# The branch gates' projections as seven block products, with token sums on GpSimd

## The chip, the cores and the metric

The kernel runs on one core of a Trainium2 chip. All data are float32. The metric is the device time of one execution in microseconds (us); the median of three runs before the change is 4063.82 us.

The engines are named as in the profile: PE is TensorE (matrix products), PEld its weight loads, DVE is VectorE, ACT is ScalarE, POOL is GpSimd, SP is SyncE, which here only issues DMAs. Each engine works through its own queue in order, and waits at a semaphore until the engine or DMA it depends on has counted it up.

## What is computed

Two transformer-like blocks run one after the other over 2048 tokens of width 1024 (and 256 context tokens in the first). The first block normalises its input to `u`, projects it, runs two recurrent mixers (branches a and b, four heads of 128 each) in two directions, and merges them. The part that matters here is the output of a branch:

```python
def rms_norm_gated(o, gain, gate):
    o = o * lax.rsqrt(jnp.mean(o * o, axis=-1, keepdims=True) + RMS_EPS) * gain
    return o.reshape(*o.shape[:-2], -1) * jax.nn.silu(gate)
```

`o` is the sum of the mixer's two directions, and `gate` is a projection of `u`: 2048 tokens by 512 features for each branch, 1024 features in both together. After it come the merge gates, another projection of the same `u` (to 2 x 1024 features) through a sigmoid.

## The kernel before

The phases follow one another, each in a block of five engine queues; a phase's first instruction on an engine comes after all engines have ended the phase before.

`phase_branch_gates` (from L1536) is the phase that changes most. `uT` holds `u` turned: eight slices of 128 features (`KT`) by 256 context tokens and 2048 tokens. The mixers' results lie in HBM as 32 groups of 512 columns (`ALL`, 16 for each branch), one array for each direction.

- The products (L1614): eight feature blocks `f` by four token blocks `b` of 512 (`BANK`), 32 in all, each the sum of eight matmuls of 128x128 by 128x512. A float32 matmul stands in the trace as two records. PSUM has eight banks; these use banks 0 to 3.
- The norm chain of output group `i`, which runs beside them. SP loads the two directions into `o[:, i % 4]` and `other[:, i % 2]` (`outputs`, L1590), once group i - 4 has been transposed and group i - 2 added. DVE's `norm(x)` does in this order: the sum of group x (L1668), the sum of squares of group x - 1 (L1672) with its small steps (L1674, L1677), and the scaling of group x - 2 (L1681). ACT squares (L1634) and takes roots (L1637). PE then transposes the scaled group (L1622, four transposes) in banks 4 to 7, and ACT copies it to `yT` with the gain (`turn`, L1649). PE does two groups after each of the product blocks 1 to 16, so that the second half of the phase is products alone.
- ACT applies Silu to each product block (L1660), and DVE multiplies it into `yT` (L1689). SP saves half of `yT` to HBM (L1604), and loads the next weights.

POOL has nothing to do in this phase but to clear semaphores.

`phase_merge_gates` (from L1705) makes its projection already in seven block products for eight. For a pair of 128-feature blocks of the output and a pair of 512-token blocks it forms sums of weight blocks on POOL (S, L1769 to L1774) and sums of token blocks on DVE (t1 to t4, L1833 to L1842), makes seven products `m1 m2 m6 m7 m5 m3 m4` of four matmuls each (L1787), and combines them on DVE out of PSUM (L1853 to L1869). `WM` holds its first weights, loaded in the phase before.

Of the kernel before, what the change touches and what calls it, by code (L numbers as in the profile page):

```python
# [14 lines left out]
ALU = mybir.AluOpType  # L15
# [3 lines left out]
P = 128  # L19
BANK = 512  # L20
DM = 1024
KT = DM // P
# [1512 lines left out]

def phase_branch_gates(chip, uT, w_in, so, a_norm_g, b_norm_g, yT, y_d, y_saved, wg_saved, WM, wm_saved):  # L1536

    nc, bank = chip.nc, chip.bank
    NF = 2 * HEADS
    NB = LATENT_BLOCKS  # L1540
    GC = BANK // P
    NG = NLC // GC
    ALL = 2 * NG
    with ExitStack() as st:
        sb = lambda n, s: st.enter_context(nc.sbuf_tensor("gates_" + n, s, F32))
        sem = lambda n: chip.semaphore("gates_" + n)
        W = [uT[:, :, s * P:(s + 1) * P] for s in range(2)]
# [4 lines left out]
        silu = sb("silu", [P, 2, SEQ])  # L1552
# [4 lines left out]
        T = Stages(sem("pe_stage"), " ".join(f"proj{b}" for b in range(NB)))  # L1557
        TT = Stages(sem("pe_turned"), "turned")
        A = Stages(sem("act_stage"), " ".join(f"silu{b}" for b in range(NB)))
        AQ, AR = Stages(sem("act_squares"), "sq"), Stages(sem("act_roots"), "rinv")  # L1560
        AT = Stages(sem("act_turned"), "turned")
        DS = Stages(sem("dve_sums"), "sum")
        DI = Stages(sem("dve_norms"), "ss eps inv")
        DO = Stages(sem("dve_scaled"), "o")
        DY = Stages(sem("dve_y"), " ".join(f"y{b}" for b in range(NB)))
        block = st.enter_context(nc.Block())
        group = lambda i: (i // NG, i % NG)
        turned = lambda B: (2 * B - 2, 2 * B - 1) if 1 <= B <= ALL // 2 else ()
# [4 lines left out]

        @block.sync
        def _(sp):
            def weights(f):
                if f >= 2:
                    sp.wait_ge(T.sem, T.at(f - 2, f"proj{NB - 1}"))
                base = C_AGATE if f < HEADS else C_BGATE - HD
                sp.dma_start(W[f % 2], w_in[:, base + f * P:base + (f + 1) * P].rearrange("(k p) n -> p k n", p=P)  # L1580
                             ).then_inc(w_loaded[f % 2], 16)
# [9 lines left out]
            for br, g in enumerate((a_norm_g, b_norm_g)):  # L1591
                sp.dma_start(gain[:, br:br + 1], g[0].rearrange("(p a) -> p a", a=1)).then_inc(gain_loaded, 16)
            outputs(0)
            outputs(1)
            for B in range(NF * NB):
                for i in (2 * B + 2, 2 * B + 3):
                    if i < ALL:
                        outputs(i)
                if B % NB == NB - 1 and B // NB + 2 < NF:
                    weights(B // NB + 2)  # L1600
            sp.dma_start(WM[:], w_in[:, C_MERGE:C_MERGE + 2 * P].rearrange("(k p) n -> p k n", p=P)).then_inc(wm_saved, 16)
            for f in range(NF):
                sp.wait_ge(DY.sem, DY.at(f, f"y{NB - 1}"))
                sp.dma_start(y_d[f], yT[:, f, PAIR:SEQ]).then_inc(y_saved[f // HEADS], 16)  # L1604

        @block.tensor
        def _(pe):
            for f in range(NF):
                pe.wait_ge(w_loaded[f % 2], f // 2 * 16 + 16)
                for b in range(NB):  # L1610
                    if f:
                        pe.wait_ge(A.sem, A.at(f - 1, f"silu{b}"))
# [3 lines left out]
                    mm.then_inc(T(f"proj{b}"), 1)  # L1616
                    for i in turned(f * NB + b):
                        pe.wait_ge(DO.sem, DO.at(i, "o"))
                        if i >= 4:
                            pe.wait_ge(AT.sem, AT.at(i - 4, "turned"))  # L1620
                        for c in range(GC):
                            tr = pe.transpose(bank[:, 4 + i % 4, c * P:(c + 1) * P], o[:, i % 4, c, :], chip.ident[:])  # L1622
                        tr.then_inc(TT("turned"), 1)

        @block.scalar
        def _(act):
# [12 lines left out]
            def turn(i):  # L1639
                br, n = group(i)  # L1640
                act.wait_ge(TT.sem, TT.at(i, "turned"))
                b = bank[:, 4 + i % 4, :].rearrange("p (c h t) -> p h c t", h=HEADS, t=C)
# [7 lines left out]
            for f in range(NF):  # L1650
                for b in range(NB):
                    B = f * NB + b
                    for i in (2 * B, 2 * B + 1):
                        norm(i)
                    for i in turned(B):
                        turn(i)
                    act.wait_ge(T.sem, T.at(f, f"proj{b}"))
                    if f >= 2:
                        act.wait_ge(DY.sem, DY.at(f - 2, f"y{b}"))
                    act.activation(silu[:, f % 2, b * BANK:(b + 1) * BANK], bank[:, b, :], ACT.Silu  # L1660
                                   ).then_inc(A(f"silu{b}"), 1)

        @block.vector
        def _(dve):
# [25 lines left out]
            early = {8: 0, 10: 1, 14: 2}  # L1690
            for B in range(ALL // 2 + 1):
                for i in (2 * B, 2 * B + 1):
                    norm(i)
                if B in early:
                    gate(early[B])
            for f in range(3, NF):
                gate(f)


PAIR = 2 * BANK  # L1700
PRODUCTS = "m1 m2 m6 m7 m5 m3 m4".split()
EARLY = "m1 m2 m6 m5 m3 m7 m4".split()


def phase_merge_gates(chip, uT, w_in, yT, y_d, y_saved, w_a_out, w_b_out, sig_d, WM, wm_saved):  # L1705
# [7 lines left out]
    with ExitStack() as st:  # L1713
        sb = lambda n, s: st.enter_context(nc.sbuf_tensor("merge_" + n, s, F32))
        sem = lambda n: chip.semaphore("merge_" + n)
        W = [WM, sb("W1", [P, KT, 2 * P])]
# [3 lines left out]
        kept = sb("kept", [P, BANK])  # L1720
        w_loaded = [wm_saved, sem("w_loaded1")]
# [7 lines left out]
        DT = Stages(sem("dve_tokens"), "t1 t2 t3 t4")  # L1729
# [10 lines left out]
        def _(sp):  # L1740
            def weights(q):
                g, br, j = where(q)
                if q >= 2:
                    sp.wait_ge(T.sem, T.at(q - 2, "m4"))
                c = C_MERGE + br * DM + j * 2 * P
                sp.dma_start(W[q % 2][:], w_in[:, c:c + 2 * P].rearrange("(k p) n -> p k n", p=P)).then_inc(w_loaded[q % 2], 16)
            weights(1)
            for br, w in enumerate((w_a_out, w_b_out)):
                sp.dma_start(uT[:, br * HEADS:(br + 1) * HEADS, 0:2 * P], w[:, 0:2 * P].rearrange("(k p) n -> p k n", p=P)
                             ).then_inc(wy_loaded, 16)  # L1750
            for q in range(2, STEPS):
                weights(q)
                if q == HALF + 1:
# [8 lines left out]
        def _(pool):  # L1762
            for q in range(STEPS):
                s = q % 2
# [3 lines left out]
                w11, w12, w21, w22 = W[s][:, LO, 0:P], W[s][:, HI, 0:P], W[s][:, LO, P:2 * P], W[s][:, HI, P:2 * P]  # L1768
# [8 lines left out]
        def _(pe):  # L1777
            for q in range(STEPS):
                g, s = where(q)[0], q % 2
# [11 lines left out]
                w11, w12, s3, w22 = W[s][:, LO, 0:P], W[s][:, HI, 0:P], W[s][:, LO, P:2 * P], W[s][:, HI, P:2 * P]  # L1791
# [6 lines left out]
                pe.wait_ge(DT.sem, DT.at(g, "t3"))  # L1798
                product("m7", s3, u(0, 1))
                product("m5", S[:, s, 0], t(0))  # L1800
# [27 lines left out]
        def _(dve):  # L1828
            def sums(g):
                u11, u12, u21, u22 = (uT[:, h, tokens(g, n)] for h in (LO, HI) for n in range(2))  # L1830
                t1, t2 = spare(2 * g), spare(2 * g + 1)
                dve.wait_ge(y_saved[g], 16 * HEADS)
                dve.tensor_tensor(t1, two(u12), two(u11), ALU.subtract).then_inc(DT("t1"), 1)  # L1833
                dve.wait_ge(DT.sem, DT.at(g, "t1"))
                dve.tensor_tensor(t2, two(u22), t1, ALU.subtract).then_inc(DT("t2"), 1)
                dve.tensor_tensor(u12, u22, u12, ALU.subtract).then_inc(DT("t3"), 1)
# [1863 lines left out]
```

## Time and profile before

| | us |
|---|---|
| median of 3 runs (lowest to highest) | 4063.82 (4062.06 to 4066.95) |
| profiled execution, span | 4063.8 |
| branch gates, first product to the first product of the merge gates | 243.55 (1499.49 to 1743.04) |
| merge gates, start of the first to start of the last matmul | 391.1 (1743.0 to 2134.1) |
| PE busy, share of the span | 3824.9 (94%) |

A timeline row gives the start, the duration, the engine, the line and operation, what is written from what, how many, and in brackets how long the engine stood idle before and what released it. Several instructions in a row of one form are merged into one row; the duration then runs from the first start to the last end. The end of a PE row is modelled and reaches some 0.2 us past the start of what follows, so steps of PE are best read from start to start.

### The profile page before, as it was taken

The page shows a single profiled execution, that of the slowest core. Times are in us where ns is not written, and L with a number is a line of the kernel's source. Part 1 is how long each engine was busy: PE and PEld are TensorE (multiplying, and loading weights), DVE is VectorE, ACT ScalarE, POOL GpSimd, SP SyncE. Part 2 cuts the span into 40 slices and gives each one's busy share as a digit, 9 for nine tenths or more (in the row PEclk, how much of TensorE's full clock was granted, in tenths as well). Part 3 has the DMA queues.
Part 4 walks back from the last instruction along what each step waited for, and adds up shares of the span by engine and source line. Part 5 has one row for each costly group of instructions (what it writes and reads, how often), then busy time and mean ns, then how long its engine had stood idle before and what let it go on. Part 6 is the DMA issues. An engine that isn't in the chain of part 4 may idle for free. (4 is left out here: it accounts for less than half of the span.)

```text
span 4063.8 us, 48829 instructions
## 1 busy us (share of the span) xinstructions
PE 3824.9 (94%) x18971; PEld 1965.7 (48%) x18971; DVE 2106.0 (52%) x3541; ACT 1296.0 (32%) x2539; POOL 724.8 (18%) x660
## 2 busy tenths in 40 slices
PE   6999899999799989999999989898989999999998
PEld 3444354444677764444444434344544355555443
DVE  6688327643566655122227767523545443443378
ACT  3333132563455547111110001111321355555400
POOL 0000010000666640022113332222200000000032
PEclk8999999999999999999999999999989999999999
DMA  5122673566655444122325633321111100000133
GB/s 189 49 50 47 107 160 100 116 133 115 183 173 172 165 132 149 64 80 91 124 73 176 207 113 126 111 91 42 42 45 34 30 1 8 8 1 6 55 127 109
DMA packets 590153, 386.33 MB, mean 95 GB/s; under 512 B 412020, under 2 KB 525784, under 8 KB 586980
## 3 DMA queue, kind: packets, MB, share of 16 engines
q1 hardware_dynamic: 573059, 315.57, 28.2%
q0 software_dynamic: 10336, 42.47, 2.9%
q10 hardware_dynamic: 6528, 25.17, 1.5%
q8 instruction: 152, 2.49, 0.3%
q14 instruction: 78, 0.63, 0.1%
HBM read 252.59 MB, written 130.55 MB: 94 GB/s over the span
## 5 line engine op out<-in xcount | busy, mean ns | idle before, releaser
L632 PE MATMUL bank<-uT,front_W 128*128 128x512 f32 (+1 forms) x1216 | 487.8, 562 | 4.6 <-ACT front_b_ L839 4.6
L564 PE MATMUL bank<-uT,front_W 128*128 128x512 f32 (+1 forms) x896 | 362.4, 562 | 0.0
L632 PEld LDWEIGHTS bank<-uT,front_W 128*128 128x128 f32 x1216 | 231.9, 192 | 252.0 <-issue 245.7
L564 PEld LDWEIGHTS bank<-uT,front_W 128*128 128x128 f32 x896 | 169.7, 190 | 182.4 <-issue 179.1
L3220 PE MATMUL bank<-kT,attn_qT 96*128 96x512 f32 (+3 forms) x640 | 250.1, 543 | 7.4 <-ACT kT L3271 6.8
L1614 PE MATMUL bank<-uT 128*128 128x512 f32 x512 | 224.3, 596 | 4.3 <-PEq L1183 4.3
L3293 ACT ACTIVATE attn_pT<-bank 128x512 f32<-128x512 f32 (+1 forms) x288 | 157.6, 574 | 124.7 <-PE bank L3235 123.2
L3220 PEld LDWEIGHTS bank<-kT,attn_qT 96*128 96x128 f32 x640 | 114.6, 191 | 132.0 <-issue 76.3
L1313 POOL TENSOR_TENSOR scan_U<-scan_U,gla_w 128x512 f32<-128x512 f32 x144 | 146.9, 1041 | 168.5 <-DVE scan_U L1501 168.5
L3248 PE MATMUL bank<-attn_pT,uT 128*64 128x256 f32 (+1 forms) x1152 | 168.8, 388 | 6.4 <-ACT attn_pT L3293 6.4
L3335 DVE TENSOR_SCALAR_CACHE_REDUCE attn_sc_big<-bank 128x512 f32<-128x512 f32 (+1 forms) x208 | 125.9, 627 | 74.4 <-PE bank L3220 72.5
L3354 DVE TENSOR_TENSOR uT<-bank,attn_spread 128x256 f32<-128x256 f32 x32 | 13.6, 425 | 288.0 <-ACT attn_spread L3301 288.0
L1614 PEld LDWEIGHTS bank<-uT 128*128 128x128 f32 x512 | 96.5, 191 | 119.8 <-issue 119.8
L1303 POOL TENSOR_TENSOR scan_SP<-scan_S,eGl 128x512 f32<-128x512 f32 x144 | 146.9, 1041 | 19.5 <-DVE scan_S L1520 13.1
L3443 POOL TENSOR_TENSOR out_S<-uT,out_b 128x512 f32<-128x512 f32 x8 | 13.1, 1637 | 692.8 <-DVE uT L3523 692.8
L1009 DVE RECIPROCAL front_q<-front_q 128x2048 f32<-128x2048 f32 (+1 forms) x8 | 110.0, 13753 | 47.5 <-ACT front_q L786 47.5
L3280 ACT ACTIVATE attn_sc_big<-attn_sc_big,attn_top 128x1920 f32<-128x1920 f32 (+3 forms) x64 | 104.3, 1629 | 94.8 <-DVE attn_top L3347 94.8
L3235 PE MATMUL bank<-ident,attn_sc_big 128*128 128x128 f32 x800 | 126.4, 286 | 1.2 <-ACT attn_sc_big L3280 1.2
L1520 DVE TENSOR_TENSOR scan_S<-scan_SP,bank 128x512 f32<-128x512 f32 x144 | 92.5, 685 | 63.2 <-PE bank L1395 63.2
L1001 DVE SCALAR_TENSOR_TENSOR front_work<-front_work,front_taps 128x2308 f32<-128x2308 f32 (+1 forms) x48 | 121.6, 2533 | 1.7
L1787 PE MATMUL bank<-yT,merge_S 128*128 128x512 f32 x256 | 117.8, 604 | 4.0 <-POOL merge_S L1774 4.0
L1820 ACT ACTIVATE merge_r<-merge_r 128x1024 f32<-128x1024 f32 x32 | 33.7, 1052 | 269.3 <-DVE merge_r L1867 266.9
(546 smaller groups left out, 7006.2 us busy)
## 6 DMA issues: line engine op xcount, KB each, us to landing
scan_gq<-gla_asks_keys_values SPq DMA_DIRECT2D x36, 768.0 KB, 7.6
scan_dq<-delta_qkv SPq DMA_DIRECT2D x32, 768.0 KB, 6.2
merge_gates<-merge_r ACTq DMA_DIRECT2D x16, 1024.0 KB
uT<-merge_gates SPq DMA_DIRECT2D x16, 1024.0 KB, 8.6
gla_asks_keys_values<-front_a SPq DMA_DIRECT2D x14, 1152.0 KB, 11.2
front_W<-in_w_in SPq DMA_DIRECT2D x28, 512.0 KB, 10.6
delta_qkv<-front_b_ SPq DMA_DIRECT2D x8, 1152.0 KB, 9.9
gla_asks_keys_values<-front_b_ SPq DMA_DIRECT2D x8, 1152.0 KB, 17.8
```

The costliest lines, as they stand in the source:

```text
L564: m = pe.matmul(bank[:, conv_bank(f, b), 0:n], W[:, f % 2, k, :], uT[:, k, t0:t0 + n], start=(k == 0), stop=(k == KT - 1))
L632: mm = pe.matmul(bank[:, b, 0:n], W[:, s, k, :], uT[:, k, t0:t0 + n], start=(k == 0), stop=(k == KT - 1))
L1001: dve.scalar_tensor_tensor(out=acc[:, lo:WIDE], in0=raw[:, f % 2, lo + t:t + WIDE], scalar=tap[:, t:t + 1], in1=acc[:, lo:WIDE], op0=ALU.m ...
L1303: nc.gpsimd.tensor_tensor(SP[d][:], S[d][:], bcast(gl, 2, P), ALU.mult).then_inc(GS(f"SP{d}"), 1)
L1313: nc.gpsimd.tensor_tensor(U[d][:], U[d][:], bcast(w, 2, P), ALU.mult).then_inc(GU(f"U{d}"), 1)
L1614: mm = pe.matmul(bank[:, b, :], W[f % 2][:, k, :], uT[:, k, CTX + b * BANK:CTX + (b + 1) * BANK], start=(k == 0), stop=(k == KT - 1))
L1787: mm = pe.matmul(bank[:, spot(q, name), :], left[:, k, :], right(k), start=(k == 0), stop=(k == H - 1))
L3220: pe.matmul(bank[:, SC0 + ring[name] % NS, 0:hi - lo], qT[:, e, i * P:(i + 1) * P], kT[0:QK, e, lo:hi], start=True, stop=True).then_inc(TS ...
L3235: m = pe.transpose(bank[:, TB0 + n % NTB, (2 * e + r) * P:(2 * e + r + 1) * P], tile_of(p, e, r)[:, c * P:(c + 1) * P], chip.ident[:])
L3248: m = pe.matmul(bank[e * DV:(e + 1) * DV, ob, r0:2 * P], vall[:, c, h * DV:(h + 1) * DV], pT[:, n % NTB, e, r0:2 * P], start=(c == 0), sto ...
L3293: act.activation(pT[:, n % NTB, :, r0:2 * P], bank[:, TB0 + n % NTB, :].rearrange("p (e t) -> p e t", e=2)[:, :, r0:2 * P], ACT.Copy).then ...
L3335: m = dve.tensor_scalar(t[:, g * BANK:g * BANK + w], bk[:, 0:w], SCALE, None, ALU.mult, ALU.max, accum_out=mx[:, s, u, plain:plain + 1])
```

## The change

In `phase_branch_gates` the 32 product blocks become 8 units of seven products, each of four matmuls on half of the features: 56 products, 224 matmuls for 256. A unit `v` is a pair of feature blocks (weights pair `p = v // 2`) by one half `g` of the tokens, in the order 0, 1, 1, 0, 0, 1, 1, 0. The step number `x` counts products, 7 to a unit.

- POOL forms the weight sums s1 to s4 (128x512) of each pair, and the token sums (128x2048) T2 of every unit but the first, T1 of every odd unit, T4 of every unit. T4 lies in T2's place. T2 of unit v waits for the product m4 of unit v - 1, T4 for m6 of its own unit.
- DVE forms t3 (128x2048, in place in `uT`), T2 and T1 of unit 0 at the start of the phase, and t3 of the other half in step 2. t3 stays in `uT`, where the merge gates use it: their sum t3 goes, and t1 and t2 are formed from it.
- DVE combines each product out of PSUM (seven instructions of 128x512 a unit; m5 gives two, m1 none); ACT keeps a copy of m1. Silu and the product with `yT` are made once for a unit, on 128x1024 (two) and 128x2048.
- One group is transposed after each product from step 3 to step 34, in banks 6 and 7; the products use banks 0 to 5.
- DVE takes `norm(x)` in step x, before the combining of product x. In step 15 it takes norm(15) to norm(17), and then gated(0), which waits for the turning of group 15.
- `WM` holds weights of this phase (pairs 1 and 3); the merge gates' first weights go to `uT`'s context columns, after unit 5.

The core of the diff:

```diff
+        W = [uT[:, :, 0:2 * P], WM[:]]
+        S = sb("S", [P, 3, H, P])
+        T1, T2 = sb("T1", [P, H, BANK]), sb("T2", [P, H, BANK])
+        T4 = T2
         @block.gpsimd
         def _(pool):
             nc.clear_and_free_semaphores(chip.ended)
+            def weights(p):
...
+                    pool.wait_ge(w_loaded[p % 2], (32, 32, 48)[p - 1])
+                    pool.wait_ge(T.sem, T.at(2 * p - 1, "m5"))
+                pool.tensor_tensor(S[:, 0], w21, w22, ALU.add).then_inc(GW("s1"), 1)
...
+            weights(0)
+            for v in range(UNITS):
+                g = half_of(v)
+                if v and v % 2 == 0:
+                    weights(v // 2)
+                if v:
+                    if v == 1:
+                        pool.wait_ge(DT.sem, DT.at(0, "other"))
+                    pool.wait_ge(T.sem, T.at(v - 1, "m4"))
+                    pool.tensor_tensor(T2[:], u(g, LO, 1), u(g, LO, 0), ALU.add).then_inc(G2("t2"), 1)
+                    pool.wait_ge(G2.sem, G2.at(v - 1, "t2"))
+                if v % 2:
+                    pool.tensor_tensor(T1[:], u(g, HI, 1), T2[:], ALU.subtract).then_inc(G1("t1"), 1)
...
+                pool.wait_ge(T.sem, T.at(v, "m6"))
+                pool.tensor_tensor(T4[:], u(g, HI, 0), T2[:], ALU.subtract).then_inc(G4("t4"), 1)
         @block.tensor
         def _(pe):
-            for f in range(NF):
-                pe.wait_ge(w_loaded[f % 2], f // 2 * 16 + 16)
-                for b in range(NB):
...
-                    for k in range(KT):
-                        mm = pe.matmul(bank[:, b, :], W[f % 2][:, k, :], uT[:, k, CTX + b * BANK:CTX + (b + 1) * BANK],
-                                       start=(k == 0), stop=(k == KT - 1))
...
+            def product(v, name, left, right):
+                x = 7 * v + PRODUCTS.index(name)
+                if x >= 6:
+                    reader, value = taken[PRODUCTS[(x - 6) % 7]]
+                    pe.wait_ge(reader.sem, reader.at((x - 6) // 7, value))
+                for k in range(H):
+                    mm = pe.matmul(bank[:, spot(v, name), :], left[:, k, :], right[:, k, :], start=(k == 0), stop=(k == H - 1))
+                mm.then_inc(T(name), 1)
+                if 0 <= x - 3 < ALL:
+                    turned(x - 3)
...
+                product(v, "m1", w11, u(g, LO, 0))
+                product(v, "m2", w12, u(g, HI, 0))
+                pe.wait_ge(GW.sem, GW.at(p, "s3"))
...
+                    pe.wait_ge(G2.sem, G2.at(v - 1, "t2"))
...
+                product(v, "m6", S[:, 1], T2)
+                product(v, "m7", s3, u(g, LO, 1))
...
+                product(v, "m5", S[:, 0], T1)
+                pe.wait_ge(GW.sem, GW.at(p, "s4"))
+                product(v, "m3", S[:, 2], u(g, HI, 1))
+                pe.wait_ge(G4.sem, G4.at(v, "t4"))
+                product(v, "m4", w22, T4)
         @block.vector
         def _(dve):
+            def gated(v):
+                p, g = v // 2, half_of(v)
+                dve.wait_ge(AT.sem, AT.at(NG * (p // (PAIRS // 2) + 1) - 1, "turned"))
+                dve.wait_ge(AS.sem, AS.at(v, "silu1"))
+                y = yT[:, 2 * p:2 * p + 2, g * PAIR:(g + 1) * PAIR]
+                dve.tensor_tensor(y, y, r[:, v % 2], ALU.mult).then_inc(DY("y"), 1)
...
+            dve.tensor_tensor(u(0, LO, 1), u(0, HI, 1), u(0, LO, 1), ALU.subtract).then_inc(DT("t3"), 1)
+            dve.wait_ge(DT.sem, DT.at(0, "t3"))
+            dve.tensor_tensor(T2[:], u(0, LO, 1), u(0, LO, 0), ALU.add).then_inc(DT("t2"), 1)
+            dve.wait_ge(DT.sem, DT.at(0, "t2"))
+            dve.tensor_tensor(T1[:], u(0, HI, 1), T2[:], ALU.subtract).then_inc(DT("t1"), 1)
...
+            for x in range(STEPS):
+                v, i = divmod(x, 7)
+                norms(x + 1)
+                if x == 2:
+                    dve.tensor_tensor(u(1, LO, 1), u(1, HI, 1), u(1, LO, 1), ALU.subtract).then_inc(DT("other"), 1)
+                if x == 2 * 7 + 1:
+                    norms(NG + 2)
+                    gated(0)
+                combine(v, PRODUCTS[i])
+                if x == 2 * 7 + 4:
+                    gated(1)
+                if v >= 3 and i == 2:
+                    gated(v - 1)
+            gated(UNITS - 1)
```

In `phase_merge_gates` the weights of step 0 are read from `uT`'s context columns, DVE's sums are t2 and t1 (two instructions for three, then t4 as before), and the product m7 reads t3 in place.

## Rows read from the trace of the kernel before

**Rows 1.** Busy time of the engines, page, part 1.

```profile
PE 3824.9 (94%) x18971; PEld 1965.7 (48%) x18971; DVE 2106.0 (52%) x3541; ACT 1296.0 (32%) x2539; POOL 724.8 (18%) x660
```

**Rows 2.** Windows: span, busy PE, PEld, DVE, ACT, POOL (counts), PEclk, DMA, GB/s.

```profile
1499.50:1637.70 138.20, 134.81 (x400) 65.33 (x401) 79.53 (x176) 103.42 (x144) 0.00 (x0) 0.99 0.44 137
1637.70:1741.00 103.30, 103.19 (x242) 45.44 (x240) 10.78 (x16) 12.16 (x19) 0.00 (x0) 1.00 0.16 56
```

**Rows 3.** Timeline, PE: product blocks and transposes of the branch gates.

```profile
1499.49 15.67 PE L1614 MATMUL bank<-uT 128*128 128x512 f32 x32 [4.26 <-PEq L1183]
...
1524.19 7.03 PE L1614 MATMUL bank<-uT 128*128 128x512 f32 x16
1531.06 1.04 PE L1622 MATMUL bank<-ident,gates_o 128*128 128x128 f32 x8
1531.94 7.03 PE L1614 MATMUL bank<-uT 128*128 128x512 f32 x16
...
1637.72 103.17 PE L1614 MATMUL bank<-uT 128*128 128x512 f32 x240
```

**Rows 4.** Timeline, all engines: end of the branch gates, start of the merge gates.

```profile
1740.92 0.60 ACT L1660 ACTIVATE gates_silu<-bank 128x512 f32<-128x512 f32 x1 [6.27 <-PE bank L1614]
1741.55 0.69 DVE L1689 TENSOR_TENSOR yT<-yT,gates_silu 128x512 f32<-128x512 f32 x1 [6.17 <-ACT gates_silu L1660]
...
1743.02 1.26 POOL L1769 TENSOR_TENSOR merge_S<-WM 128x512 f32<-128x512 f32 x1 [244.87 <-POOLq L1544]
1743.04 3.40 DVE L1833 TENSOR_TENSOR yT<-uT 128x2048 f32<-128x2048 f32 x1 [0.79 <-PEq L1544]
...
1744.36 3.19 POOL L1771 TENSOR_TENSOR merge_S<-merge_S,WM 128x512 f32<-128x512 f32 x1
```

**Rows 5.** Timeline, DVE and POOL: sums of 128x2048 side by side.

```profile
3859.02 2.29 DVE L3592 TENSOR_TENSOR out_WT<-uT,out_WT 128x2048 f32<-128x2048 f32 x1 [0.35 <-DMA uT<-in_w_out]
3859.12 6.55 POOL L3454 TENSOR_TENSOR uT<-uT 128x2048 f32<-128x2048 f32 x1 [3.62 <-DMA uT<-in_w_out]
...
3861.42 6.41 DVE L3595 TENSOR_TENSOR out_WT<-uT,out_WT 128x2048 f32<-128x2048 f32 x1
```

**Rows 6.** Groups, POOL: a sum of 128x2048 with DVE on PSUM beside it.

```profile
L2198 POOL TENSOR_TENSOR yT<-yT 128x2048 f32<-128x2048 f32 x1 | 4.5, 4513 | 0.0
```

**Rows 7.** Timeline: a POOL sum, and DVE reading PSUM beside it.

```profile
1880.23 1.27 POOL L1772 TENSOR_TENSOR WM<-WM 128x512 f32<-128x512 f32 x1
...
1880.68 0.69 DVE L1855 TENSOR_TENSOR merge_r<-bank,merge_kept 128x512 f32<-128x512 f32 x1 [2.28 <-PE bank L1787]
```

**Rows 8.** Timeline, branch gates: from the transposes of a group to the next sum.

```profile
1522.73 0.60 PE L1622 MATMUL bank<-ident,gates_o 128*128 128x128 f32 x4
...
1523.36 0.32 SPq L1590 DMA_DIRECT2D gates_o<-mixer_outputs  x1
...
1526.75 0.69 DVE L1668 TENSOR_TENSOR gates_o<-gates_o,gates_other 128x512 f32<-128x512 f32 x1 [3.11 <-DMA gates_other<-mixer_outputs]
1527.36 0.68 DVE L1672 TENSOR_REDUCE gates_ss<-gates_sq 128x4 f32<-128x512 f32 x1
...
1528.37 0.66 DVE L1681 TENSOR_TENSOR gates_o<-gates_o,gates_ss 128x512 f32<-128x512 f32 x1
1528.95 0.68 DVE L1668 TENSOR_TENSOR gates_o<-gates_o,gates_other 128x512 f32<-128x512 f32 x1
```

**Rows 9.** Groups, ACT: a sigmoid of 128x1024, and the gain copies of 128x512.

```profile
L1820 ACT ACTIVATE merge_r<-merge_r 128x1024 f32<-128x1024 f32 x32 | 33.7, 1052 | 269.3 <-DVE merge_r L1867 266.9 <-DVE merge_r L1869 2.4
L1649 ACT ACTIVATE yT<-bank,gates_gain 128x512 f32<-128x512 f32 x32 | 27.3, 910 | 12.0 <-PE bank L1622 11.9
```

**Rows 10.** Timeline, PE and POOL, merge gates: the wait before the third product.

```profile
1750.79 3.31 POOL L1774 TENSOR_TENSOR merge_S<-WM,merge_S 128x512 f32<-128x512 f32 x1
...
1754.15 6.33 PE L1787 MATMUL bank<-yT,merge_S 128*128 128x512 f32 x8 [4.00 <-POOL merge_S L1774]
```

**Rows 11.** Windows, the stretch behind that wait.

```profile
1754.10:1757.00 2.90, 2.85 (x4) 1.30 (x5) 2.74 (x2) 0.00 (x0) 2.90 (x1) 0.50 0.00 0
```

**Rows 12.** Timeline, PE, a later phase: two products behind a shorter wait.

```profile
2361.61 7.10 PE L2218 MATMUL bank<-residual_WT,residual_S 128*128 128x512 f32 x16 [2.55 <-POOL residual_S L2192]
```

More of the change, by code:

```diff
@@ L1543, in phase_branch_gates @@
     ALL = 2 * NG
+    PAIRS = HEADS
+    UNITS = 2 * PAIRS
+    STEPS = 7 * UNITS
+    half_of = lambda v: (0, 1, 1, 0)[v % 4]
+    late_half = [2 * p + (1 if half_of(2 * p + 1) else 0) for p in range(PAIRS)]
     with ExitStack() as st:
@@ L1564, in phase_branch_gates @@
         DO = Stages(sem("dve_scaled"), "o")
-        DY = Stages(sem("dve_y"), " ".join(f"y{b}" for b in range(NB)))
+        DY = Stages(sem("dve_y"), "y")
+        taken = {"m1": (A, "s1"), "m2": (DC, "c11"), "m6": (DC, "u2"), "m7": (DC, "u3"), "m5": (DC, "c22"), "m3": (DC, "c12"),
+                 "m4": (DC, "c21")}
         block = st.enter_context(nc.Block())
         group = lambda i: (i // NG, i % NG)
-        turned = lambda B: (2 * B - 2, 2 * B - 1) if 1 <= B <= ALL // 2 else ()
+        tokens = lambda g, n: slice(CTX + g * PAIR + n * BANK, CTX + g * PAIR + (n + 1) * BANK)
+        u = lambda g, half, n: uT[:, half, tokens(g, n)]
         @block.gpsimd
@@ L1593, in _ @@
+            for br, gn in enumerate((a_norm_g, b_norm_g)):
+                sp.dma_start(gain[:, br:br + 1], gn[0].rearrange("(p a) -> p a", a=1)).then_inc(gain_loaded, 16)
             outputs(0)
             outputs(1)
[L1595 to L1601, printed above, removed]
@@ L1602, in _ @@
-            for f in range(NF):
-                sp.wait_ge(DY.sem, DY.at(f, f"y{NB - 1}"))
-                sp.dma_start(y_d[f], yT[:, f, PAIR:SEQ]).then_inc(y_saved[f // HEADS], 16)
+            weights(1)
+            for i in range(2, ALL):
+                outputs(i)
+                if i == NG - 1:
+                    weights(2)
+                if i == ALL - 4:
+                    weights(3)
+            save(0)
+            save(1)
+            sp.wait_ge(T.sem, T.at(5, "m4"))
+            sp.dma_start(W[0], w_in[:, C_MERGE:C_MERGE + 2 * P].rearrange("(k p) n -> p k n", p=P)).then_inc(wm_saved, 16)
@@ L1649, in turn, with keep, gate @@
                 act.activation(y, b, ACT.Copy, scale=gain[:, br:br + 1]).then_inc(AT("turned"), 1)
[L1650 to L1661, printed above, removed]
+            def keep(v):
+                if v:
+                    act.wait_ge(DC.sem, DC.at(v - 1, "u2"))
+                act.wait_ge(T.sem, T.at(v, "m1"))
+                act.activation(kept[:], bank[:, spot(v, "m1"), :], ACT.Copy).then_inc(A("s1"), 1)
+            def gate(v, n):
+                act.wait_ge(DC.sem, DC.at(v, ("c12", "c21")[n]))
+                act.activation(r[:, v % 2, n, :], r[:, v % 2, n, :], ACT.Silu).then_inc(AS(f"silu{n}"), 1)
+            for x in range(STEPS):
+                v, i = divmod(x, 7)
+                if 0 <= x - 3 < ALL:
+                    turn(x - 3)
+                if x <= ALL:
+                    norm(x)
+                if i == 0:
+                    keep(v)
+                    if v:
+                        gate(v - 1, 1)
+                if i == 6:
+                    gate(v, 0)
+            gate(UNITS - 1, 1)
         @block.vector
@@ L1690, in _ @@
[L1690 to L1702, printed above, removed]
+            def gated(v):
+                p, g = v // 2, half_of(v)
+                dve.wait_ge(AT.sem, AT.at(NG * (p // (PAIRS // 2) + 1) - 1, "turned"))
+                dve.wait_ge(AS.sem, AS.at(v, "silu1"))
+                y = yT[:, 2 * p:2 * p + 2, g * PAIR:(g + 1) * PAIR]
+                dve.tensor_tensor(y, y, r[:, v % 2], ALU.mult).then_inc(DY("y"), 1)
@@ new lines, in _ @@
+            for x in range(STEPS):
+                v, i = divmod(x, 7)
+                norms(x + 1)
[9 more added lines that the diff above has]
+                    gated(v - 1)
```

162 lines of the change are left out of this document (113 added, 49 removed).

## The prediction

> **What bounds the kernel now.** I read the busy shares first, then windows over the phase, then PE's timeline, then the queues beside it. PE is busy for 94% of the span [rows 1]. In the branch gates it is the bound throughout: 134.8 of 138.2 us in the half with the norm chain, 103.2 of 103.3 us in the half without, at a granted clock of 0.99 and 1.00 [rows 2]. In the first half DVE works 79.5 us of the 138; in the second it is nearly idle; POOL does nothing in either [rows 2].
>
> PE's timeline gives the prices [rows 3]. From 1524.19 to 1531.06 a block of 16 records runs in 6.87 us, 0.429 us a record, and eight transposes take 0.88 us, 0.44 us a group. So the 512 records are 219.7 us and the 32 groups 14.1 us. The last run of 240 records ends at 1637.72 + 103.0 = 1740.7; the phase's 241.2 us hold 7.5 us beyond the two. Of these 1.8 lie in the first 32 records (15.5 us to the next row for 13.7), and 5.7 are waits before transposes.
>
> **The products removed.** 56 products of eight records are 448; 64 records fewer by 0.429 us are **-27.5 us**, all of it on the engine that bounds the phase. The old waits before transposes go with the old schedule (**-5.7**); the new one's are counted below from nothing.
>
> **The end of the phase.** Now 2.4 us lie between PE's last column and the next phase: 0.2, a Silu of 0.60, a product with yT of 0.69, and 0.8 for the engines to meet [rows 4]. After it: 0.2, a combination of 0.69, a Silu of 128x1024, priced by the sigmoid of that size at 1.05 [rows 9], a product of 128x2048 at 2.29 [rows 5], 0.8: 5.1 us, **+2.7**. At the start of the merge gates one DVE sum less gains nothing: POOL's fourth sum, for which PE waits until 1754.15 [rows 10], stands behind three DVE sums before the change and after it.
>
> **What POOL and DVE do to each other.** This decides the sign. At 3859 a POOL sum of 128x2048 starts 0.1 us behind a DVE sum of that size; DVE takes its usual 2.29 us, POOL ends at 3865.67, 4.4 us after DVE, and the next DVE sum, started at 3861.42, takes 6.41 us: it ends 2.2 us after POOL [rows 5]. Each stands still for the other's whole instruction. The start of the merge gates shows the same in turns: POOL 1.26, DVE 3.40, POOL 3.19 [rows 4]. A POOL sum of 128x2048 with DVE on PSUM beside it takes 4.51 us [rows 6], and a DVE instruction with one operand in PSUM isn't held (0.69 us beside a POOL sum of 1.27) [rows 7]. So the combinations of the products are safe; the norm chain's sum (o and other) and its scaling (o and ss), two SBUF operands each, are not. No row shows these two beside POOL; I take them to behave as the large sums do.
>
> The Trainium skill's page "SBUF — State Buffer", section "Who interferes with whom", says that a VectorE instruction with two SBUF inputs and a GpSimd instruction that reads SBUF hold the shared port one after the other for the whole instruction, and that a reduction on VectorE never contends. The trace agrees for the large sums (6.41 us for 2.29); by the page both instructions of the chain would be held and the reduction between them not, which is what I assume; were the scaling free, the lower price below would fall from 2.0 to nothing.
>
> **How much delay the norm chain bears.** A step of the first half is one product and one group: 3.43 + 0.44 = 3.87 us. The loads of group x may start once group x - 4 is transposed, behind product x - 1. From that transpose's start to DVE's sum are 4.02 us (1522.73 to 1526.75) [rows 8], so the sum starts 4.02 - 3.87 = 0.15 us after product x ends, however early DVE is free: four buffers tie it to PE. Sum 0.61, reduction and small steps 1.01, scaling 0.58 [rows 8]: group x - 2 is scaled 2.4 us after product x, and PE wants it after product x + 1, at 3.87. The slack is **1.45 us**.
>
> POOL's T2 and T4 are released by the end of a product (m4, m6), also some 0.2 us after it by the Silu's start behind its product [rows 4], and last 4.46 us from start to start. If POOL comes first, the sum starts at 4.66 and the scaled group is ready at 6.9: PE waits 3.05. If DVE's sum comes first, POOL holds from 0.76 to 5.22, the scaling ends at 5.8: PE waits 2.0. The two releases are 0.05 us apart, so I take the middle, 2.5.
>
> In the steps with a chain (0 to 34, units 0 to 4) there are:
> - nine such sums, T4 of five units and T2 of four: 9 x 2.5 = 22.5 (18.0 to 27.5);
> - T1 of units 1 and 3, straight behind T2 with no slack left, 4.46 less the 1.0 us of reduction that runs meanwhile: 2 x 3.5 = 7.0;
> - the start: the weight sums (1.1 each) and DVE's t3, T2, T1 (2.2 each) take turns, so m6 waits until 7.8 for 6.9; T1 ends near 10, s4 near 11, and T4 lies across DVE's second sum. Carried forward, group 0 is scaled at 20.8 where PE could have it at 14.9, and group 1 costs 1.3 more: 8.3, less the 2.9 of T4 counted above, 5.4;
> - step 15: gated(0) waits for group 15, transposed behind product 18. From there 0.6 to ACT, 0.7 of copying, 2.3 of product, three combinations (2.1) and a norm step (2.2) are 7.9 us until group 16 is scaled, and PE wants it 3.9 us on: 4.0. Who stands behind the wait: the combinations 15 to 17 and norm(18); PE has six banks and isn't short of them;
> - gated(1) to gated(3), 2.29 us in DVE's queue where 0.95 is free: 3 x 1.3 = 3.9;
> - weight sums of two pairs, 1.27 each, against the slack: 2 x 0.7 = 1.4.
>
> Together **+44.2** (39.7 to 49.2).
>
> **The clock.** Behind the merge gates' wait of 4.2 us eight records took 6.33 us and the granted clock was 0.50, 1.2 GHz [rows 10, 11]; that is 2.9 us over 3.43. Behind a wait of 2.55 us sixteen took 7.10, full speed [rows 12]. Three of my waits are over 4 us (groups 0, 4 and 16 or 17): 3 x 2.9, of which the chain, late by then, gets about half back: **+4.4** (0 to 8.7).
>
> **What is hidden.** In units 5 to 7 the chain is over: T2 takes 4.5 us, with a gated product ahead of it 6.8, and m1 and m2 give 6.87; T4 has three products. The gain copies (0.91 at most in the mean [rows 9]) and the two Silu of a unit fit ACT's step, its table loads too, as it waits for nothing that PE needs within a step. Weights are asked for two units ahead. A bank is taken again six products on. If one of these covers is gone, it shows as a wait before m6 or m1.
>
> **The sum:** -27.5 - 5.7 + 2.7 + 44.2 + 4.4 = +18.1 us. The profiled execution's span, 4063.8, is the median to the last digit shown, so the forecast is **4082 us**; with the terms' ends, -30.5 + 39.7 = +9 and -30.5 + 49.2 + 8.7 = +27: 4073 to 4091.
>
> **Rivals.**
> - *Shared by rate, not held: faster.* The merge gates' start can also be read as both engines slowed (2.29 to 3.40, a factor of 1.48) [rows 4, 5]. Then the chain's 1.19 us of two-operand work grows by 0.6 us a step, inside the slack of 1.45, and the nine sums and T1 cost nothing; left are gated(0) and little at the start, some 10 us: -30.5 + 10 = -20, **4043**. The same follows if POOL's sums wait for gaps in DVE's queue. It decides from a delay under 1.45 us a sum. The 6.41 us row speaks against it: its end lies 2.2 us behind POOL's, an undisturbed sum.
> - *Waits that overlap: no change.* While PE waits, POOL's next release moves too, and a wait can swallow another (T4 in the wait for gated(0), T2 in m5's). With a third of the 44 gone: 4063.8 - 30.5 + 30 + 2 = **4066**.
> - *The clock falls behind every wait: slower still.* If waits of 2.9 us suffice, eleven more products run at half speed, half of it regained: +17, about **4098**. Between 2.55 and 4.2 us no row decides.
> - The change does what it says as far as the code shows: the records fall to 448 whatever the time does.
>
> **Chances.** Forecast 0.58, the clock 0.12, overlap 0.14, shared by rate 0.16. A difference of 0.2% (8 us) is what the runs can tell from none. Slower: 0.58 + 0.12 and a little of the overlap, 0.72; same 0.12; faster 0.16. The range takes in the overlap and most of the clock's case: 4054 to 4102, which leaves out the faster rival and a tail above.
>
> **What would show it.** 448 records in the products' line; sums and scalings of gates_o with a maximum of 4 us and more where they are 0.69 now; T2, T1 and T4 on POOL at 4.5 to 6.8; PE idle before transposes by DVE's scaling for 35 us or more, most waits 2 to 3 us, the longest at groups 4 and 16 to 18; PE unbroken from unit 5 on; 5 us between last product and merge gates. I am wrong if gates_o keeps its 0.69 us, if POOL's sums are those that wait, or if PE waits in units 5 to 7.

## The result

The changed kernel takes **4086.69 us** (4083.01 to 4087.11), the kernel before 4064.7 (4062.06 to 4066.95), four runs each: ratio 1.0048, 95% interval 1.0034 to 1.0061. It is slower by 22 us; 18.1 were forecast.

Lines of the changed kernel are renumbered: products L1688 (L1614 before), transposes L1679 (L1622), the norm chain's sum L1775 (L1668), its reduction L1779 (L1672), the small one-operand instruction L1781 (L1674), its scaling L1788 (L1681), POOL's sums T2, T1 and T4 L1623, L1626 and L1630.

The busy shares of the profile after, against [rows 1]: POOL has 110 us more, DVE 96, and PE only 10 fewer.

```profile
PE 3814.6 (93%) x18907; PEld 1962.2 (48%) x18907; DVE 2202.0 (54%) x3575; ACT 1275.6 (31%) x2515; POOL 834.6 (20%) x695
```

Windows of the branch gates, with the chain (first row) and without it, against [rows 2], in the same columns:

```profile
1500.80:1691.10 190.30, 152.80 (x408) 70.71 (x409) 157.96 (x203) 84.19 (x125) 73.47 (x24) 0.91 0.36 116
1691.10:1763.27 72.17, 72.17 (x171) 31.86 (x168) 31.88 (x24) 11.26 (x12) 40.97 (x12) 1.00 0.12 44
```

The half without the chain is bound by PE as before: no idle time, full clock. The half with it lost 37.5 us of PE, its clock fell from 0.99 to 0.91, and DVE is now busy for 158 of 190 us.

What PE waited for in the phase (who waited, for whom: total, times, longest):

```profile
PE bank L1679 <- DVE gates_o L1788: 36.5, 13, 6.5
```

PE's timeline after, with the first product, the start and seven of the thirteen waits before transposes, each with the product behind it, against [rows 3]:

```profile
1500.80 8.80 PE L1688 MATMUL bank<-uT 128*128 128x512 f32 x16 [4.51 <-PEq L1183]
1510.57 3.70 PE L1688 MATMUL bank<-gates_T,gates_S 128*128 128x512 f32 x8 [0.97 <-POOL uT L1608]
...
1520.22 0.66 PE L1679 MATMUL bank<-ident,gates_o 128*128 128x128 f32 x4 [2.51 <-DVE gates_o L1788]
1520.71 3.60 PE L1688 MATMUL bank<-gates_T,gates_S 128*128 128x512 f32 x8
...
1543.37 1.11 PE L1679 MATMUL bank<-ident,gates_o 128*128 128x128 f32 x4 [6.33 <-DVE gates_o L1788]
1544.28 5.96 PE L1688 MATMUL bank<-uT 128*128 128x512 f32 x8
...
1560.91 0.66 PE L1679 MATMUL bank<-ident,gates_o 128*128 128x128 f32 x4 [2.92 <-DVE gates_o L1788]
1561.40 3.60 PE L1688 MATMUL bank<-gates_T,gates_S 128*128 128x512 f32 x8
...
1609.95 0.66 PE L1679 MATMUL bank<-ident,gates_o 128*128 128x128 f32 x4 [4.03 <-DVE gates_o L1788]
1610.44 5.29 PE L1688 MATMUL bank<-gates_T,WM 128*128 128x512 f32 x8
...
1626.11 1.12 PE L1679 MATMUL bank<-ident,gates_o 128*128 128x128 f32 x4 [6.48 <-DVE gates_o L1788]
1627.02 5.56 PE L1688 MATMUL bank<-uT,WM 128*128 128x512 f32 x8
...
1643.23 0.66 PE L1679 MATMUL bank<-ident,gates_o 128*128 128x128 f32 x4 [2.91 <-DVE gates_o L1788]
1643.72 5.30 PE L1688 MATMUL bank<-gates_T,gates_S 128*128 128x512 f32 x8
...
1677.35 0.66 PE L1679 MATMUL bank<-ident,gates_o 128*128 128x128 f32 x4 [1.96 <-DVE gates_o L1788]
1677.84 5.30 PE L1688 MATMUL bank<-gates_T,gates_S 128*128 128x512 f32 x8
```

A product of eight records steps by 3.43 at full speed and shows as 3.60. One of 4.8 to 6.0 ran in part at the clock's lower level: the granted clock is 0.59 in the product at 1544.3, 0.67 in the one at 1643.7, and 1.00 in the one at 1561.4. Behind a wait of 2.92 us the product is at full speed, behind 2.91 it is slowed.

The chain's groups on DVE after (busy, mean ns of one, idle before); before, the sum took 690 ns, the scaling 663, the small instruction 170:

```profile
L1775 DVE TENSOR_TENSOR gates_o<-gates_o,gates_other 128x512 f32<-128x512 f32 x32 | 49.6, 1553 | 20.3 <-DMA gates_other<-mixer_outputs 20.3
L1788 DVE TENSOR_TENSOR gates_o<-gates_o,gates_ss 128x512 f32<-128x512 f32 x32 | 27.6, 863 | 0.0
L1779 DVE TENSOR_REDUCE gates_ss<-gates_sq 128x4 f32<-128x512 f32 x32 | 21.6, 676 | 0.8 <-ACT gates_sq L1730 0.8
L1781 DVE TENSOR_SCALAR gates_ss<-gates_ss 128x4 f32<-128x4 f32 x32 | 19.7, 615 | 1.1
```

So 27.6 + 6.4 + 14.2 = 48.2 us of holds, on sum, scaling and small instruction (32 times the difference of the means); the reduction has none. DVE's and POOL's timelines show a hold on the last two, one behind the other:

```profile
1534.45 3.77 DVE L1781 TENSOR_SCALAR gates_ss<-gates_ss 128x4 f32<-128x4 f32 x1
1538.26 0.18 DVE L1784 RECIPROCAL gates_ss<-gates_ss 128x4 f32<-128x4 f32 x1
1538.35 4.97 DVE L1788 TENSOR_TENSOR gates_o<-gates_o,gates_ss 128x512 f32<-128x512 f32 x1
```

```profile
1533.32 4.87 POOL L1623 TENSOR_TENSOR gates_T<-uT 128x2048 f32<-128x2048 f32 x1 [13.97 <-PE bank L1688]
1538.27 4.50 POOL L1626 TENSOR_TENSOR gates_T<-uT,gates_T 128x2048 f32<-128x2048 f32 x1
```

T2 runs until 1538.19 and the small instruction until 1538.22; T1 until 1542.77, the scaling until 1543.32: PE's wait of 6.33 above. The reciprocal between them isn't held.

The end of the phase and the start of the merge gates, all engines, against [rows 4, 10]:

```profile
1764.18 1.06 ACT L1755 ACTIVATE gates_r<-gates_r 128x1024 f32<-128x1024 f32 x1 [2.38 <-DVE gates_r L1823]
1765.34 2.29 DVE L1795 TENSOR_TENSOR yT<-yT,gates_r 128x2048 f32<-128x2048 f32 x1 [1.19 <-ACT gates_r L1755]
...
1767.95 8.57 PE L1936 MATMUL bank<-uT 128*128 128x512 f32 x16 [4.53 <-PEq L1554]
...
1779.07 3.70 PE L1936 MATMUL bank<-yT,merge_S 128*128 128x512 f32 x8 [2.55 <-POOL merge_S L1923]
```

### The profile page after: what moved, and what is told of

It is laid out like the page before. It is cut to its first block and busy times, and to the rows that moved or that the text cites. A ratio compares the mean times of both kernels' runs of the same rounds, so it can differ in the third digit from the quotient of the medians.

```text
span 4085.4 us, 48806 instructions
## 1 busy us (share of the span) xinstructions
PE 3814.6 (93%) x18907; PEld 1962.2 (48%) x18907; DVE 2202.0 (54%) x3575; ACT 1275.6 (31%) x2515; POOL 834.6 (20%) x695
## 5 line engine op out<-in xcount | busy, mean ns | idle before, releaser
L479 POOL TENSOR_TENSOR front_work<-front_neg_beta,ctri 128x256 f32<-128x256 f32 x18 | 12.6, 721 | 593.5 <-DVE front_neg_beta L1065 511.6
L3383 PEld LDWEIGHTS bank<-ident,attn_sc_big 128*128 128x128 f32 x800 | 86.5, 142 | 68.1 <-issue 55.4
## 6 DMA issues: line engine op xcount, KB each, us to landing
gla_asks_keys_values<-front_b_ SPq DMA_DIRECT2D x8, 1152.0 KB, 17.8
```

The lines of the kernel that those rows point to most:

```text
L3383: m = pe.transpose(bank[:, TB0 + n % NTB, (2 * e + r) * P:(2 * e + r + 1) * P], tile_of(p, e, r)[:, c * P:(c + 1) * P], chip.ident[:])
```

## The experiments

The theory is the forecast's: POOL's sums hold DVE's SBUF instructions for their whole length, the norm chain then reaches PE late, and PE's clock falls behind some of the waits. Ratios are to the kernel before, run beside each; the changed kernel's is 1.0048, and what an experiment gains on it is taken from the two ratios (0.001 is 4.1 us). A trace is of one run: in e3 and e7 it is the fastest of them, 7 and 5 us below the median, so their waits are on the low side. The edits are shown shortened: semaphore calls, other lines that follow from an edit, and repeats of one are left out. "Holds" are counted as above, from the means of the chain's instructions.

**e1_write_only**, each of POOL's sums T2, T1 and T4 (4.5 us) replaced by two fills (3.6):

```diff
-pool.tensor_tensor(T2[:], u(g, LO, 1), u(g, LO, 0), ALU.add)
+fill(T2, G2("t2"))
...
+pool.memset(t[:], 0.25)
+pool.memset(t[:], 0.25)
```

> Leaves out the token sums on POOL: T2, T1 and T4 are filled with a constant by two fills each, which write SBUF and read nothing; waits, order and the consumers are those of the changed kernel, and a pair of fills lasts about as long as the sum (some 4 us, from 0.525 us for a fill of 128x512). Theory 'held': what costs time is that a POOL sum and a DVE instruction with two SBUF operands stand still for each other; then the sums and scalings of gates_o fall back to 0.69 us and 0.66 us, PE's waits before transposes fall by the nine sums and the two T1 (29.5 us) and most of the slow clock (15 us): about 4045 us (4038 to 4056). Rival 'queue': DVE's own added work and its order (combinations, gated(0) ahead of its time) make the chain late, whatever POOL does; then no change, 4080 to 4090.

Measured: 4044.3 us (4042.52 to 4047.63), ratio 0.9951 (0.9936 to 0.9966). PE's waits before transposes fall to 8.4 us. These waits and three groups of DVE, then DVE's and POOL's timelines beside two fills:

```profile
PE bank L1685 <- DVE gates_o L1794: 8.4, 8, 4.0
```

```profile
L1781 DVE TENSOR_TENSOR gates_o<-gates_o,gates_other 128x512 f32<-128x512 f32 x32 | 26.0, 815 | 18.5 <-DMA gates_other<-mixer_outputs 18.5
L1794 DVE TENSOR_TENSOR gates_o<-gates_o,gates_ss 128x512 f32<-128x512 f32 x32 | 23.2, 724 | 0.0
L1787 DVE TENSOR_SCALAR gates_ss<-gates_ss 128x4 f32<-128x4 f32 x32 | 11.8, 370 | 1.1
```

```profile
1539.99 0.69 DVE L1781 TENSOR_TENSOR gates_o<-gates_o,gates_other 128x512 f32<-128x512 f32 x1 [0.98 <-DMA gates_other<-mixer_outputs]
1540.59 0.68 DVE L1785 TENSOR_REDUCE gates_ss<-gates_sq 128x4 f32<-128x512 f32 x1
1541.31 0.52 DVE L1787 TENSOR_SCALAR gates_ss<-gates_ss 128x4 f32<-128x4 f32 x1
```

```profile
1540.00 1.80 POOL L1621 MEMSET gates_T<- 128x2048 f32 x1 [4.16 <-PE bank L1694]
1541.86 1.80 POOL L1624 MEMSET gates_T<- 128x2048 f32 x1
```

The same products, waits and queues, without POOL reading SBUF, are 39 us faster: the change's own gain is there, and the holds eat it. (The fills are also 0.9 us shorter than a sum; what a sum does to one instruction is shown in the rows above, not by this difference.) The sum runs its 0.69 beside a fill. The small instruction doesn't: it ends at 1541.83, 0.03 after the fill. The Trainium skill's page "SBUF — State Buffer", section "Who interferes with whom", tells the two apart: two SBUF inputs contend with a GpSimd instruction that reads SBUF, not with one that only writes, while a one-operand `tensor_scalar` can enter a mode that takes both ports, and then contends with GpSimd. The trace agrees (0.69 beside the fill, 0.52 for 0.17). The forecast used the first half of that section and passed over the second.

**e2_quarters**, each sum of 128x2048 as four of 128x512:

```diff
-pool.tensor_tensor(T2[:], u(g, LO, 1), u(g, LO, 0), ALU.add)
+for k in range(H):
+    z = pool.tensor_tensor(T2[:, k], u(g, LO, 1)[:, k], u(g, LO, 0)[:, k], ALU.add)
```

> Each token sum on POOL is issued as four sums of 128x512 in place of one of 128x2048. Theory 'held for a whole instruction': DVE gets in between two quarters, so that no instruction of the chain is held for more than 1.3 us; a step loses up to two or three such holds, about 1 us over its slack of 1.45, in place of 2.5 to 3; waits fall by some 18 us and the slow clock with them: about 4060 us (4050 to 4070), with no gates_o instruction over 2 us. Rival 'shared by rate' or 'queue': the same amount of POOL work runs beside the same DVE work, so nothing changes, 4080 to 4090.

Measured: 4064.28 us (4062.32 to 4067.55), ratio 0.9998 (0.9988 to 1.0007), as forecast. Waits before transposes and the chain's groups on DVE:

```profile
PE bank L1685 <- DVE gates_o L1794: 21.1, 13, 4.0
```

```profile
L1781 DVE TENSOR_TENSOR gates_o<-gates_o,gates_other 128x512 f32<-128x512 f32 x32 | 35.7, 1117 | 11.4 <-DMA gates_other<-mixer_outputs 11.3
L1794 DVE TENSOR_TENSOR gates_o<-gates_o,gates_ss 128x512 f32<-128x512 f32 x32 | 35.0, 1094 | 0.0
L1787 DVE TENSOR_SCALAR gates_ss<-gates_ss 128x4 f32<-128x4 f32 x32 | 12.1, 377 | 1.1
```

The same sums in smaller pieces cost 20 us less. No instruction of the chain takes over 1.81 us, so each hold is shorter than the slack of a step; but the holds also add up to less, 13.7 + 13.8 + 6.6 = 34.1 us for 48.2. This run doesn't tell which of the two gained the time.

**e3_dve_sums**, T2, T1 and T4 on DVE, in its order of steps:

```diff
-pool.tensor_tensor(T4[:], u(g, HI, 0), T2[:], ALU.subtract)
+dve.tensor_tensor(T4[:], u(half_of(v), HI, 0), T2[:], ALU.subtract)
```

> All token sums go to DVE, in its queue behind the combination of m4 (T2, T1) and of m6 (T4); POOL keeps the weight sums. Theory 'held': DVE loses 2.29 us for each sum where it lost up to 4.5 while POOL had the port, so the waits fall from about 40 us to about 25, and some of the slow clock goes: about 4062 us (4052 to 4072). Rival 'queue': DVE is the engine that is overloaded, and 19 more instructions of 2.29 us, eleven of them beside the chain, make it worse by up to 25 us: 4095 to 4112.

Measured: 4062.32 us (4055.02 to 4066.38), ratio 0.9991 (0.9982 to 1.0), as forecast; waits 19.2 us. DVE does 43 us more work of its own and the kernel is 23 us faster than the changed one: a sum costs DVE 2.28 as its own work and up to 4.3 as a hold.

**e4_six_buffers**, a longer ring for o:

```diff
-o = sb("o", [P, 4, GC, P])
+o = sb("o", [P, 6, GC, P])
```

> The ring of mixer outputs (o) gets six buffers for four, POOL's sums stay as they are. Theory 'slack': four buffers tie DVE's sum to the transposes four groups before, so that the chain has 1.45 us in hand; with six the sum of group x can start when the product before it is combined, 3.2 us earlier, and the slack is about 4.8 us, more than one hold of 4.5. Then only T1 behind T2, gated(0) and the start still cost: waits fall by about 25 us, the slow clock by about 10: about 4052 us (4044 to 4064). Rival 'DVE full': the holds and DVE's own work fill its time, and no buffer helps: 4078 to 4090.

Measured: 4072.88 us (4069.96 to 4076.94), ratio 1.0019 (1.001 to 1.0028): **missed**, 12 us of the 35 expected. Waits of PE, and the sum on DVE:

```profile
PE bank L1679 <- DVE gates_o L1788: 28.1, 12, 6.5
```

```profile
L1775 DVE TENSOR_TENSOR gates_o<-gates_o,gates_other 128x512 f32<-128x512 f32 x32 | 45.3, 1418 | 3.5 <-DMA gates_other<-mixer_outputs 3.5
```

The wait for loads is gone as planned, 20.3 us to 3.5, but PE's fall by 8.4 only. The time falls between the two cases. DVE is busy for 157 of the 177 us in the half with the chain: with the holds it has little time left to get ahead. That this is why the ring gave a third of what was expected is read from these figures; no run isolates it.

**e5_no_gate_wait**, the first gated products without their wait:

```diff
-norms(NG + 2)
-gated(0)
+ungated(0)
...
+dve.wait_ge(AS.sem, AS.at(v, "silu1"))
+dve.tensor_tensor(r[:, v % 2], r[:, v % 2], r[:, v % 2], ALU.mult)
```

> The changed kernel, but the gated products of units 0 and 1 multiply r with itself as soon as the gate is there: VectorE no longer waits for the transposed group 15, and the norm chain is not run two groups ahead there (this leaves out the product with yT for these two units). The forecast has one wait of TensorE of 4.0 from this place, and the changed kernel shows one of 4.03. If that wait is worth itself, 4087 - 4 = 4083; with a slow product behind it gone too, down to 4079. If VectorE is simply full at this place, the time is found again in the next waits before transposes and the kernel takes 4085 to 4089.

Measured: 4077.86 us (4074.21 to 4080.38), ratio 1.0028 (1.0018 to 1.0038): 8 us. Waits are 32.3 us, 4.2 fewer, and the one of 4.03 at this place is gone; five products are slowed for seven. The forecast's 4.0 for this place holds, and a wait costs more than its length where it takes the clock along (the lower end of the first case).

**e6_dve_six** is e3 with six buffers and the chain four groups ahead before gated(0); **e8_dve_six_spread** also stretches the chain's second half:

```diff
-norms(NG + 2)
+norms(NG + 4)
```

```diff
+step_of = [c if c < 19 else 19 + (22 * (c - 19)) // 15 for c in range(ALL + 3)]
```

> Token sums on VectorE as in e3_dve_sums, with six buffers for the groups of o in place of four, and the norm chain run four groups ahead before the first gated product instead of two. Nothing is held by GpSimd but beside the weight sums. If what is left of the waits in e3_dve_sums (19.2 in 10) comes from VectorE running late in single steps, the larger ring takes most of it and the kernel takes 4045 to 4052, near the 4044 of the run whose fills hold little. If VectorE has too much work over the whole dense part of the norm chain (about 148 of work in 35 steps of 3.84, by the durations without holds), more buffers only move the waits later: 4056 to 4063, no faster than e3_dve_sums by over 6.

> As e6_dve_six, and the norm chain of groups 16 to 31 is spread over steps 19 to 41 instead of 19 to 34, with the gated product of unit 4 after the last group. The work is the same, only its rate falls. If VectorE's load in the dense part is what is left, this takes 4040 to 4047; if single late steps are, it equals e6_dve_six within 3.

Measured: 4055.61 us (4053.42 to 4061.66), ratio 0.9976 (0.9965 to 0.9987), and 4050.25 (4047.13 to 4054.53), ratio 0.996 (0.9945 to 0.9975). Both fall between the cases: the ring and the groups ahead gave 6, the spreading another 6 or 7, and neither alone is what was left. Each of these steps is about as large as the intervals, which overlap; the two together are clear. The longest waits of e8_dve_six_spread:

```profile
PE bank L1678 <- DVE gates_T L1840: 4.9, 1, 4.9
...
PE bank L1669 <- DVE gates_o L1778: 3.5, 3, 2.3
```

The chain hardly makes PE wait any more; now a product waits for T4, which stands on DVE behind gated(0).

**e7_quarters_six** has e6's ring and groups ahead on e2, **e9_quarters_six_spread** e8's spreading as well.

> e9_quarters_six_spread without the spreading: token sums on GpSimd in quarters, six buffers for o, the norm chain four groups ahead before the first gated product, and the chain at one group a step up to step 34. e9_quarters_six_spread took 4048.4. If the spreading gave most of its gain over e2_quarters (4064.3), this takes 4056 to 4063; if the ring and the groups ahead did, 4048 to 4054.

> As e8_dve_six_spread, but the token sums stay on GpSimd, each as four of 128x512, so that a VectorE operation is held for a quarter as long, while the holds add up to the same. If the holds matter by their sum over the dense part (VectorE full), spreading the chain takes most of what e2_quarters still waited (21.1): 4043 to 4051. If they matter one by one, wherever one falls before a transpose, it stays at 4056 to 4063.

Measured: 4053.34 us (4048.6 to 4056.8), ratio 0.9972 (0.9961 to 0.9982), and 4048.36 (4045.92 to 4049.93), ratio 0.9955 (0.9939 to 0.9972). Of the 18 us gained on e2 the ring and the groups ahead gave 11, the spreading 7, the latter within overlapping intervals. The 11 are no more than the 12 that the ring alone gave in e4, so these runs don't show that a ring pays better where the holds are short. Nor do e9's holds add up to those of the changed kernel, as its expectation assumed: they are 37.1 us (means of 1094, 1196 and 393 ns) for 48.2.

**e10_no_scalar**, the changed kernel without the small instruction on DVE:

```diff
-dve.tensor_scalar(ss[:, n, 1, :], ss[:, n, 0, :], 1.0 / P, EPS1, ALU.mult, ALU.add)
-act.activation(ss[:, i - 1, 3, :], ss[:, i - 1, 2, :], ACT.Sqrt)
+act.activation(ss[:, i - 1, 1, :], ss[:, i - 1, 0, :], ACT.Sqrt, bias=eps[:, 0:1], scale=1.0 / P)
```

> The changed kernel without the small instruction of one operand in the norm chain: ScalarE's root takes the scale and the small constant, and VectorE's reciprocal follows it. In the changed kernel that instruction was 615 ns in the mean for 170 before, 14.2 us of holds, beside 34 on the sum and the scaling. If each of GpSimd's sums holds one VectorE instruction, the next that wants two operands or this one, the holds move to the sum and the scaling (34 grows to 42 or more) and the kernel takes 4080 to 4088. If this instruction is held besides, by a sum that would have held no other, the holds go with it and the kernel takes 4070 to 4078.

Measured: 4074.75 us (4070.13 to 4079.71), ratio 1.0021 (1.0012 to 1.0031). The chain's two instructions on DVE:

```profile
L1789 DVE TENSOR_TENSOR gates_o<-gates_o,gates_ss 128x512 f32<-128x512 f32 x32 | 47.4, 1483 | 1.1
L1779 DVE TENSOR_TENSOR gates_o<-gates_o,gates_other 128x512 f32<-128x512 f32 x32 | 39.8, 1246 | 18.0 <-DMA gates_other<-mixer_outputs 17.9
```

The holds moved, as the first theory said (26.2 + 17.8 = 44.0 us, from 34), but the time is the second's. An account that fits, though no run isolates it: in the dense part all of DVE's time counts. It has 32 x 0.21 = 6.7 us of its own work fewer and 4.2 of holds, 10.9 together; the kernel gained 11. PE's own rows give the gain another way: waits of 28.1 us for 36.5, and four slowed products for seven.

Read together, the changed kernel, e10, e2 and e1, all with four buffers and the same order, have holds of 48.2, 44.0, 34.1 and 12.4 us and waits before transposes of 36.5, 28.1, 21.1 and 8.4. The waits follow the sum of the holds, whether they come in long pieces or short ones; no run keeps the sum and changes only the length of a piece.

**e11_best** is e9 and e10 together.

> e9_quarters_six_spread and the edit of e10_no_scalar together, as a candidate for the best version. VectorE has 32 instructions of 393 ns fewer (12.6 us, of which 5.4 without a hold). Where VectorE's time still costs anything, 4042 to 4047; where the remaining 10 us of waits are single ones (the first group, 2.5, and the first gated product, 5.6), no change: 4046 to 4050.

Measured: **4041.42 us** (4040.17 to 4041.67), ratio 0.994 (0.9926 to 0.9955): faster than both kernels, 24 us below the one before and 44 below the changed one, and just below the lower case. It is 6 us below e9, within overlapping intervals. PE's waits before transposes:

```profile
PE bank L1689 <- DVE gates_o L1797: 5.6, 3, 3.0
```

## Why the prediction was right, and where its terms were off

The phase closes in PE's own rows. From the first product's start to the last one's end it is 262.46 us; 448 records at 0.429 and 32 groups at 0.44 are 206.3, waits 37.5, which leaves 18.7: 13.8 of clock, 1.8 at the start, as before the change, and 3.1 that are mostly the modelled ends of PE's rows.

| term | forecast | after |
|---|---|---|
| products removed | -27.5 | -27.5 |
| old waits | -5.7 | -5.7 |
| waits: start, with the first T4 | 7.9 | 4.4 |
| waits: T2, T4, T1 of units 1 to 4, gated(1) to gated(3), weight sums | 32.3 | 29.1 |
| wait: gated(0) | 4.0 | 4.0 |
| clock | 4.4 | 13.8 |
| modelled ends of rows, 0.17 at each of 14 waits, and small rests | 0 | 3.1 |
| end of the phase | 2.7 | 2.3 |
| start of the merge gates | 0 | -2.6 |
| sum | 18.1 | 20.9 |

The spans differ by 21.6: 1.3 of it lie ahead of the phase (its first product starts at 1500.80 for 1499.49), and 0.7 are regained behind the merge gates; what caused either is not shown.

- **Held, not shared.** Right, and the step that decided the sign: a mean of 1553 ns for the sum, 2.9 to 5.0 us for one instruction held by T2, T1 or T4, and the gain there as soon as POOL only writes (e1). The rival of sharing by rate falls. POOL's sums in this phase took 4.50 to 4.92 us; the 6.8 at the upper end of the forecast's range did not occur.
- **The price of one sum.** Right in size: the six single T2 and T4 of units 1 to 4 cost 1.96 to 2.97 (forecast 2.5), T2 with T1 6.33 and 6.48 (6.0).
- **Where the hold falls.** Wrong in one point: only the sum and the scaling, "two SBUF operands each", were taken as held and the small instruction as free, but it bears 14.2 of the 48.2 us. The price of a POOL sum stayed, since it holds the chain for about its length wherever it lands; in e10, without that instruction, most of its holds moved to the other two.
- **The start** was sized too high by 3.5: T1 of unit 0 ends at 1509.4, 8.6 after the first product for "near 10", and the chain's first two sums have run by 1512.8. The forecast's own sum is 0.4 short here: it takes off 2.9 for the T4 that it had counted at 2.5.
- **The end of the phase**, PE unbroken from unit 5 on, and gated(0): right within 0.4.
- **The clock** is the term that was mis-sized: 4.4 forecast, 13.8 measured. Seven products, in part at the lower level, lost 12.4 and three groups of transposes 1.4. The forecast had three products at 2.9, half of it regained; a slowed product lost 1.2 to 2.4, 1.8 in the mean, so that the number was more wrong than the price. "Three of my waits are over 4 us" was right in number (the group 0 of the forecast waited 2.51, unit 3's T2 with T1 6.48 in its place), and behind those three it fell; but it fell behind four waits of 1.96 to 2.97 too. This is part of the rival *the clock falls behind every wait*, which had eleven more slowed products. Waits that came 6.7 smaller in sum, and the 2.6 below, hid most of it: that the sum came out within 4 us is in part luck.
- **The merge gates' start** was put at nothing and gave 2.6 back: from the first product to the fourth 14.66 us for 17.28. Behind the longer end of the phase (PE idle for 4.53) the first sixteen records take 8.57 us for 7.11, the first of them at the lower level (granted clock 0.50 from 1767.9 to 1770), but they run inside a wait that POOL's fourth sum sets: it still ends 11.1 after the start. The wait left is 2.55 for 4.00, and the eight records behind it run in 3.70 for 6.33 [rows 10].
- **Overlap.** Some: T4 of unit 0 and the weight sums left less than they were given, and gated(1) to gated(3), given 3.9, show no wait of their own. 6.7 of the 44.2 in all, not a third. (The rival's sum is 4065, not 4066.)

## What to carry to other kernels

An operation moved to an idle GpSimd is not free where VectorE's chain beside it uses SBUF operands: price it as a hold of its whole length on one instruction of the chain, against the slack of one step. Cutting it into four pieces shorter than that slack gained 20 us here, with less held in sum as well. Count every instruction of the chain that can be held, the smallest too. A longer ring gave 12 us here, and with the chain run ahead 6 and 11 in two other versions; it did not remove the waits of a chain whose engine was busy for 157 of 177 us.

## What the runs showed of the hardware

- A VectorE instruction of one operand, 128x4 in size, took 3.76 us for 0.17 beside a GpSimd sum, and waited for the end of a mere fill (0.52), beside which a sum of two SBUF operands took its usual 0.69.
- The length of a wait does not say whether TensorE's clock falls. In PE's timelines of the changed kernel and the eleven experiments, of the waits in this phase between 1.94 and 3.93 us, 22 had a slowed product behind them (4.8 to 5.3 us for 3.6) and 18 had not; the shortest that had was 1.96, the longest that had not 3.93. All of over 4.0 had, none of under 1.9. What else decides stays open; no run took it apart.
